# Three adaLN slabs loaded among layer 0's experts instead of behind them, with their products ahead of the branch

## What was changed

Three of the four slabs (17, 18 and 19) get places of their own, which hold other data earlier and later, and are loaded behind experts 2, 4 and 6. SyncE no longer loads them where the last experts' places come free, and only moves those semaphores on. Their products, with slab 16's, stand right behind the last expert's, ahead of the branch. ScalarE copies their result inside the branch, on either side of it. Of the last expert's six stores, SyncE issues four, and ScalarE two; before, ScalarE issued all six.

```diff
+    early_slab = [fixed(f"early_slab{i}", [P, SLOT], offset=at) for i, at in enumerate((hT_at, A0 + 44 * KB, A0 + 60 * KB))]
...
             def ada_rows(n, at=None, side=False):
...
-                pe.wait_ge(*full(ada_loads[n]))
+                if 17 <= n < 20:
+                    pe.wait_ge(sem["early_ada"], 16 * len(early_slab))
+                else:
+                    pe.wait_ge(*full(("ahead", 0) if n == 16 else ada_loads[n]))
...
                 if l == 0:
                     dealt_experts()
+                    for n in range(16, 20):
+                        ada_rows(n, 4)
...
                 with pe.If(crowded > dealt_first[l]):
                     if l == 0:
+                        pe.wait_ge(*read_by(("ada", ada_group(19)[0])))
                         pe.wait_ge(sem["back_lo"], 1)
                         experts(1)
...
                     pe.wait_ge(*total(1, None, "x_added", phases[1][1] - 1, 4))
-                    for n in range(16, 20):
-                        ada_rows(n, 4)
                     join_tokens()
                     ada_turn(19)
...
                         elif LANE[kind][e % 2] < SLOTS:
                             sp.wait_ge(sem[over], count)
-                            fill(first_after[LANE[kind][e % 2]])
+                            if LANE[kind][e % 2] == 0:
+                                fill(first_after[0])
+                            else:
+                                sp.sem_inc(slot_full[LANE[kind][e % 2]], 16)
...
                             if e + 1 < N_EXPERTS:
                                 store_y(e)
+                            if e in (2, 4, 6):
+                                to, n = early_slab[e // 2 - 1], 16 + e // 2
+                                sp.dma_start(to[:].rearrange("p (k n) -> p k n", k=KT), source(ada_loads[n])[0]).then_inc(sem["early_ada"], 16)
+                    sp.wait_ge(sem["y_kept"], 2 * N_EXPERTS)
+                    _, rest = y_homes(N_EXPERTS - 1)
+                    for c in range(4):
+                        sp.dma_start(rest[c], y_out[1][REST * c:REST * (c + 1), 512:512 + SEG]).then_inc(sem["y_stored1"], 16)
...
                     act.wait_ge(sem["y_kept"], 2 * N_EXPERTS)
-                    near, rest = y_homes(N_EXPERTS - 1)
+                    near, _ = y_homes(N_EXPERTS - 1)
                     for half in range(2):
                         act.dma_start(near[half], y_out[1][NEAR * half:NEAR * (half + 1), 0:512]).then_inc(sem["y_stored1"], 16)
-                    for c in range(4):
-                        act.dma_start(rest[c], y_out[1][REST * c:REST * (c + 1), 512:512 + SEG]).then_inc(sem["y_stored1"], 16)
 
                 def join_tokens():
-                    ada_keep(19)
...
                     if l == 0:
+                        ada_keep(19)
                         act.wait_ge(sem["rows_back"], 16)
...
                 with act.Else():
+                    if l == 0:
+                        ada_keep(19)
                     skip_phase(act, "act", 2 * l + 1)
```

More of the change, by code:

```diff
@@ L319, in build @@
         act_made feed_low feed_high silu_made act_kept y_kept
-        query_there
+        query_there early_ada
         rows_there0 rows_there1 y_stored0 y_stored1 row_of_ready tok_there0 tok_there1 tok_there2 tok_there3
@@ L520, in ada_place @@
         def ada_place(n):
-            gap = {10: gap_slab[0], 11: slab[LANE[UP][1]], 12: gap_slab[1], 13: gap_slab[2]}
+            gap = {10: gap_slab[0], 11: slab[LANE[UP][1]], 12: gap_slab[1], 13: gap_slab[2],
+                   17: early_slab[0], 18: early_slab[1], 19: early_slab[2]}
             return front_slab[n][:] if n < len(front_slab) else gap[n][:] if n in gap else slot(ada_loads[n])
```

## The computation

```python
for l in range(DEPTH):
    sh1, sc1, g1, sh2, sc2, g2 = split(silu(c) @ w_ada[l] + b_ada[l], 6)        # w_ada[l]: 1024 x 6144
    csh1, csc1, cg1, csh2, csc2, cg2 = split(silu(c_ctx) @ w_ada[l] + b_ada[l], 6)
    ...                                                     # parallel mixer, residual
    f = grouped_moe(concatenate([h2_ctx, h2_lat]), w_router, router_bias,
                    w_gate[l], w_up[l], w_down[l])          # top group, top 2 experts in it
    ctx = ctx + cg2 * f[:, :n_ctx]
    x = x + g2 * f[:, n_ctx:]
return rms_norm(x, final_g)

def grouped_moe(...):
    for e in range(N_EXPERTS):
        h_e = silu(t @ w_gate[e]) * (t @ w_up[e])
        out = out + combine[:, e:e + 1] * (h_e @ w_down[e])
```

## The kernel as it stood

| | us |
|---|---|
| median of 3 runs | 1486.58 |
| lowest, highest run | 1483.94, 1488.86 |
| the profiled execution | 1485.83, span 1483.8 |
| PE busy in the span | 1398.8 (94%) |
| PE share of the chain that ended last | 83% |

### Profiler output for the unedited kernel

One profiled execution on the slowest core, in us unless ns is written; L12 is line 12 of the kernel. 1 busy time (PEld: TensorE's weight loads), 2 busy tenths in 40 slices (PEclk: granted clock), 3 DMA queues, 4 the chain that ended last, 5 costly groups with the idle time before them and its releaser, 6 DMA issues.

```text
span 1483.8 us, 20348 instructions
## 1 busy us (share of the span) xinstructions
PE 1398.8 (94%) x8268; PEld 884.1 (60%) x8268; DVE 683.2 (46%) x1170; ACT 515.0 (35%) x914; POOL 171.6 (12%) x179
## 2 busy tenths in 40 slices
PE   3999999998999998999999959989998998999997
PEld 2786668645888854444444438876766996334333
DVE  4477996465744443111000034778586874222112
ACT  5554452356333342111111136544347453111102
POOL 0006980000000000000000030067000000000000
PEclk9999999999999999999999968999999999999999
DMA  9871014572131558999999975111444765999993
GB/s 358 245 173 66 15 43 170 208 256 104 57 114 57 230 211 277 388 390 392 405 397 409 388 285 199 57 57 57 171 170 171 277 235 227 398 428 428 426 429 130
DMA packets 102661, 352.34 MB, mean 237 GB/s; under 512 B 23072, under 2 KB 26272, under 8 KB 87968
## 3 DMA queue, kind: packets, MB, share of 16 engines
q1 hardware_dynamic: 98656, 337.96, 59.6%
q0 software_dynamic: 2976, 10.49, 2.2%
q10 hardware_dynamic: 928, 2.49, 0.4%
HBM read 341.48 MB, written 13.63 MB: 239 GB/s over the span
## 4 chain that ended last, share of the span: by engine, by line
PE 83%; DVE 6%; POOL 4%; ACT 3%; DMA 2%; issue 1%; SPq 0%; DVEq 0%; ACTq 0%; POOLq 0%
PE bank L1177 8%; PE bank L1440 7%; PE bank L845 4%; PE bank L1188 4%; PE bank L1206 4%; PE bank L1462 4%; PE bank L983 3%; PE bank L985 3%; PE bank L988 3%; PE bank L737 3%; PE bank L756 3%; PE bank L693 2%; PE bank L1473 2%; PE bank L1213 2%; PE bank L869 2%; POOL pair L2402 2%
## 5 line engine op out<-in xcount | busy, mean ns | idle before, releaser
L1177 PE MATMUL bank<-slab,feed 128*64 128x512 f32 x512 | 115.1, 602 | 0.3 <-ACT feed L2162 0.3
L1440 PE MATMUL bank<-narrow_slab,picked 128*64 128x512 f32 x256 | 113.3, 595 | 0.2 <-ACT picked L2324 0.2
L1441 PE MATMUL bank<-narrow_slab,picked 128*64 128x512 f32 x256 | 113.3, 595 | 0.0
L845 PE MATMUL bank<-hT,ring 128*128 128x512 f32 (+1 forms) x256 | 104.4, 546 | 0.0
L3038 DVE TENSOR_TENSOR f_acts<-bank,f_silu 64x512 f32<-64x512 f32 x16 | 12.2, 764 | 188.1 <-ACT f_silu L2168 188.1
L2434 POOL DMA_INDIRECT feed_rows<-token_table,slot_token x16 | 14.7, 916 | 558.9 <-DVE slot_token L2970 350.7
L1177 PEld LDWEIGHTS bank<-slab,feed 128*64 128x64 f32 x512 | 36.2, 138 | 71.5 <-issue 71.5
L3192 DVE TENSOR_TENSOR hidden<-bank,gated 64x512 f32<-64x512 f32 x16 | 17.4, 1085 | 132.6 <-ACT gated L2313 132.6
L1440 PEld LDWEIGHTS bank<-narrow_slab,picked 128*64 128x64 f32 x256 | 33.7, 137 | 65.5 <-issue 64.0
L845 PEld LDWEIGHTS bank<-hT,ring 128*128 128x128 f32 x256 | 47.0, 195 | 33.6 <-issue 32.0
L869 PEld LDWEIGHTS bank<-pair 128*128 128x128 f32 x384 | 49.0, 197 | 21.9 <-DVE pair L2676 13.1
(11 more groups left out here) (415 smaller groups left out, 2980.4 us busy)
## 6 DMA issues: line engine op xcount, KB each, us to landing
ring<-in_w_in SPq DMA_DIRECT2D x23, 2048.0 KB, 9.1
ring<-in_w_ada SPq DMA_DIRECT2D x16, 2048.0 KB, 11.3
slab<-in_w_gate SPq DMA_DIRECT2D x16, 2048.0 KB, 15.0
slab<-in_w_up SPq DMA_DIRECT2D x16, 2048.0 KB, 19.0
slab<-in_w_down SPq DMA_DIRECT2D x16, 2048.0 KB, 19.7
narrow_slab<-in_w_gate SPq DMA_DIRECT2D x16, 2048.0 KB, 16.2
narrow_slab<-in_w_up SPq DMA_DIRECT2D x16, 2048.0 KB, 20.7
narrow_slab<-in_w_down SPq DMA_DIRECT2D x16, 2048.0 KB, 23.6
```

Of the source, the lines that this page charges most:

```text
L845: mm = T.matmul(beside[0][:, a:TOK], w[:, k, c * P:(c + 1) * P], hT[:, k, a:TOK], start=(k == 0), stop=(k == KT - 1))
L1177: mm = T.matmul(bank[e % 2][NEAR * kind:NEAR * (kind + 1), :], feed[e % 2][:, k, 0:NEAR], w[kind][:, k, :], start=(k == 0), stop=(k == KT ...
L1440: T.matmul(bank[0][0:64, :], x, gate[:, k, :], start=(k == 0), stop=(k == KT - 1))
L1441: mm = T.matmul(bank[0][64:128, :], x, up[:, k, :], start=(k == 0), stop=(k == KT - 1))
```

## Forecast, written ahead of the run

Layer 0's expert stage was taken as bound by TensorE and the transfer engines, both full. 1486.6 us + 13.5 for the stage - 6.5 behind it = 1493.5, forecast as 1493 us, between 1486 and 1498.

## Timing with the edit

Change in run time: +0.6%.

| | before | after |
|---|---|---|
| median | 1485.77 us (5 runs) | 1496.25 us (5 runs) |
| lowest, highest run | 1483.80, 1488.86 | 1490.93, 1496.84 |
| span of the profiled execution | 1483.8 us | 1494.4 us |

The changed kernel is slower: its time is 1.006 of the time before (95% interval 1.0045 to 1.0076), 10.5 us by the medians.

The account below looks back on a forecast made before the run.

Parts of the forecast that it names:

- Where the kernel is bound: Layer 0's expert stage: TensorE busy 17.40 of 17.40 us per expert, transfer engines as full (1.01, 401 GB/s).
- The strongest way to the other side: Expert stage: engines can exceed 401 GB/s and take 6.3 MB without holding TensorE; 1480 us; chance of faster 0.12.
- The loss in the stage: Layer 0's expert stage: 6.3 MB take 15.7 us, 1 to 2 us hidden; last down product 13 to 14 us later.
- The margin: Late in layer 0's expert stage: an up slab lands about 1 us before its product, hiding 1 to 2 us.
- The gain behind the last expert: After the last down product: gather begins about 6 us behind it instead of 12.5, so 6 to 7 us sooner.
- That the adaLN products add nothing to the saving: Behind the last expert: adaLN products (9 us) move into the wait for the gather, whose shadow hid them before too.
- The sum: Whole kernel: 1486.6 + 13.5 - 6.5 = 1493.5 us; forecast 1493 us, slower.

## Looking back

### Why the prediction was right, and where it was off

**Where the kernel is bound.** The prediction said that layer 0's expert stage has TensorE and the transfer engines both full, so that three more slabs must hold TensorE up. That held, and it is the main cause of the slowdown: with only an eighth of each of the three slabs loaded, the rest of the change kept, the stage took 264.80 us, as before (264.71), instead of 280.90, and the kernel 1481.5 us instead of 1496.25. What ended the two waits is seen in the changed kernel's trace: expert 8's up slab landed at 713.4 us and its product began at 713.46, expert 10's landed at 754.2 and its product began at 754.32. During the waits the transfer engines were busy for 1.00 and 1.01 of the time. The Trainium skill, "HBM Reference", Specifications (TRN2), states that a core which streams alone reaches about 425 GB/s, limited by its 16 DMA engines; the traces agree where slabs alone are streamed, 426 to 429 GB/s in the slices of layer 1's experts, while an expert of layer 0, with its small stores and its gather, had 401 before.

**The strongest way to the other side**, that the full share was only waiting and the engines had room for 6.3 MB, did not occur. The share alone would not have told: at 1.00 to 1.03 the engines moved 312 and 351 GB/s in the two waits and 428 and 429 behind them. The times do: with the same loads spread over ten experts instead of four, TensorE waited 10.9 us for gate and up slabs instead of 10.7, the stage still took 13.6 us more than before, and the kernel took 1495.4 us.

**The loss in the stage was the term that was mis-sized.** The prediction expected 13 to 14 us: the time of the added bytes, less 1 to 2 us of margin. Measured were 16.2. The waits themselves were 7.34 + 3.39 = 10.7 us, less than the bytes alone ask for, and the gate and up products behind each of them took 9.73 and 9.78 us instead of 7.09, which is 5.3 us more. The prediction priced a wait only as its own length and left out that TensorE's clock falls in it. The granted clock was 1.00 ahead of the waits, 0.50 in 710 to 715 us, which is 1.2 of 2.4 GHz, and 1.00 again in 720 to 730 us; the second wait went the same way. The margin was also smaller than the prediction took it: the up slab that it looked at, the last expert's, landed 1.8 us ahead of its product, but the one of the expert before it only 0.3 us ahead.

How much of the 5.3 us is a loss on top of the waits is not shown. Part of it would have been waited anyway, since the transfers went on while TensorE ran slowly: in a kernel whose expert stage does the same work (with all six stores issued by ScalarE) the waits came to 12.9 us and the longer products to 3.3, and the stage took 281.03 us, as good as the same. Part of it seems to be one: with the loads spread the stage took 13.6 us more than before, the size that was forecast, with one run of slow products instead of two; and in the changed kernel expert 14's up slab landed 2.1 us ahead of its product, 0.3 us before, so TensorE was by then some 1.8 us further behind the transfers than it had to be (an estimate from these two figures). The loads' places differ there as well. Products meant to fill the waits stood one expert ahead of them, so they do not settle it.

**The gain behind the last expert** was forecast at 6 to 7 us and came a little larger. The gather of the stored rows began 4.97 us after the last down product instead of 12.49, and layer 1's first product came 7.1 us earlier, counted from the start of the last down product. The reason given, that the three slabs still streamed ahead of the last stores, was the right one, and the two queues were a small part of it: with the stores split over two queues and the slabs left behind the experts the gather began 12.0 us after the last product and the kernel took 1487.2 us, the same as before; with the slabs moved and all six stores from one queue it began 6.1 us after it. The Trainium skill, "DMA: Bandwidth & Descriptors", Issuing engines are not separate DMA queues, states that transfers issued by several engines run on the same 16 DMA engines and that issuing from more of them saves only the issue time; the two runs agree: by the second queue the last store was issued 0.5 and 1.4 us sooner after the last product, and the gather came 0.5 and 1.2 us sooner.

**That the adaLN products add nothing to the saving** fits the traces, but was not tried alone. They took 7.1 us right behind the last expert, instead of 9.0 after a wait of 6.9, and both times they ended while the gathered rows were still on their way (VectorE's first sum of such rows began 4.2 us behind them before, and 7.0 us after).

**The sum** came to 1493.5 us, with +13.5 us for the expert stage and -6.5 for what lies behind it; measured were 1496.25, inside the range and 2.8 us above the sum. By the traces the two terms were +16.2 and -7.1, so that a loss taken 2.7 us too small and a gain taken 0.6 us too small partly cancelled, by luck. The 1.5 us that are left of the spans' 10.6 are -1.8 ahead of the stage and +3.3 in layer 1, which also varied by 4 us in a kernel that does the same work there as before (only the stores split over two queues); they are not put down to anything.

### What to carry to other kernels

Before moving a load into a stage "where TensorE hides it", look whether the transfer engines have room there: a queue that is never empty, and a time from issue to landing that grows from expert to expert (18.2 to 22.0 us here) while only a microsecond of margin is left, say that the time of the added bytes comes back as lost time of TensorE (16.2 us here, for three slabs of 2.1 MB, which take 15.7 us at the 401 GB/s of an expert). Idle transfer time is worth looking for elsewhere: between this stage and layer 1, in 860 to 868 us of the kernel before, the engines moved 87 GB/s at a share of 0.30. And where TensorE has to wait, look at the products behind the wait too: here they took 2.6 and 2.7 us longer at the lower clock.

### What the runs showed of the hardware

The clock's loss did not follow the length of the waits. Behind waits of 0.71 to 1.74 us the gate and up products took 7.09 us as ever; behind 3.39 us they took 9.78, behind 3.61 us 8.78, behind 4.84 us 9.98, behind 7.34 us 9.73, behind 7.89 us 9.09 and behind 9.28 us 8.67. So one wait of 7.9 us cost 2.0 us in the products behind it, and two waits of 7.3 and 3.4 us cost 5.3.

SyncE itself can be held up by its issues: in the changed kernel the issue of a slab took 0.35 us as a rule, and 8.81 and 5.89 us (at 682.54 and 727.35) behind the second and the third early slab. That the transfers ahead of it held it is likely but not shown. The transfer engines stayed busy meanwhile, 1.00 of both stretches, but a store or a load behind it in SyncE's programme waits too.

```profile
727.35 5.89 SPq L1678 DMA_DIRECT2D slab<-in_w_gate  x1
```
